# One-hot rows of a routed expert layer in fours, scaled on another engine, and laid out by steps

## What was changed

The steps of the gates' work are counted by the tiles of u0, u1 and u2 (0 to 47), and tables say what is done in which. Four tokens (a quad) share one instruction on VectorE that makes the one-hot rows; the gate is put in by ScalarE, which scales each of the four rows in place. The places' marks are one instruction for all heads, their product with the keys' numbers moves to GpSimd. The quads of block zero lie in steps 7 to 22, two a step, those of block one in steps 27 to 34, four a step. A third activations buffer lets u2 begin before part zero is gated, at steps 39, 41, 43 and 45; the low halves of the gated values take the place of the activations. Removed bodies stand above.

```diff
-STORE_AT = {12 + 2 * i: 1 for i in range(8)} | {27 + i: 1 for i in range(5)}
+ROUTE_AT = {1: 1, 4: 1, 5: 2, **{s: 1 + (s % 3 == 2) for s in range(6, 21)}}
+MARKS_AT = {0: ((0, 0), (0, 1)), 21: ((1, 0),), 22: ((1, 1),)}
+SUMS_AT, TURN_AT = {2: (0, 0), 3: (0, 1), 23: (1, 0), 24: (1, 1)}, {4: 0, 25: 1}
+QUADS, QUADS_AT = S // 4, {}
+for _i in range(16):
+    QUADS_AT[7 + _i] = range(2 * _i, 2 * _i + 2)
+for _i in range(8):
+    QUADS_AT[27 + _i] = range(QUADS // 2 + 4 * _i, QUADS // 2 + 4 * _i + 4)
+STORE_AT = {}
+for _s, _qs in QUADS_AT.items():
+    for _q in _qs:
+        if _q % 4 == 3:
+            STORE_AT[_s + 1] = STORE_AT.get(_s + 1, 0) + 1
+GATE_AT = {0: (7, 9, 11, 13), **{p: (0, 4, 8, 12) for p in range(1, PARTS)}}
...
-        hid_e = [at("hid_e_hi", PH0, [P, PT, S], F32R), at("hid_e_lo", PH0 + 16 * KB, [P, PT, S], F32R)]
-        acts = [at(f"acts{i}", PH0 + (32 + 16 * i) * KB, [P, PT, S]) for i in range(2)]
+        ACTS_AT = [PH0 + 32 * KB, PH0 + 48 * KB, PH0 + 16 * KB]
+        acts = [at(f"acts{i}", a, [P, PT, S]) for i, a in enumerate(ACTS_AT)]
...
-        eq = at("eq", PH0 + 56 * KB, [P, PH, TOPK, TOPK])
+        eq = [[at(f"eq{b}{i}", PH0 + k * KB, [P, PH, TOPK, TOPK]) for i, k in enumerate(ks)] for b, ks in enumerate(((48, 56), (8, 0)))]
...
+        picked = at("picked", PH0 + 16 * KB, [P, NB, 3, NE])
+        by_choice = at("by_choice", PH0 + 29 * KB, [P, 3, S])
+        hot1 = [[at(f"hot1_{b}{i}", PH0 + 2 * i * KB, [P, 4, N_KEYS]) for i in range(n)] for b, n in enumerate((4, 8))]
+        hot2 = [[at(f"hot2_{b}{i}", SCR + (16 + 2 * i) * KB if i < 4 else PH0 + (13 + 2 * i) * KB, [P, 4, N_KEYS]) for i in range(n)]
+                for b, n in enumerate((4, 8))]
+        N_HOT = (4, 8)
+        def hots(q):
+            b = q // (QUADS // 2)
+            return hot1[b][q % N_HOT[b]], hot2[b][q % N_HOT[b]]
+        def hot_freed(q):
+            b = q // (QUADS // 2)
+            return max(q - N_HOT[b] + 1, b * (QUADS // 2))
+        def hot2_ready(q):
+            if q < QUADS // 2:
+                return hot2_pool, q + 1
+            k, j = (q - QUADS // 2) // 4, q % 4
+            return (hot2_pool, QUADS // 2 + 2 * k + j + 1) if j < 2 else (hot2_dve, 2 * k + j - 1)
...
+            def build_g():
+                for step in range(3 * PT):
+                    if step in TURN_AT:
+                        b = TURN_AT[step]
+                        open_bank(4, (turn_in, b + 1))
+                        e.wait_ge(picked_in, b + 1)
+                        turn(4, [picked[:, b, k, :] for k in range(3)]).then_inc(turn_mm, 1)
+                    for q in QUADS_AT.get(step, ()):
+                        open_bank(side_bank(q), (stage_in, q + 1))
+                        e.wait_ge(hot1_act, q + 1)
+                        e.wait_ge(*hot2_ready(q))
+                        first, second = hots(q)
                         for k in range(4):
-                            h = (t4 + k) % N_HOT
-                            last = e.matmul(psum[side_bank(t4 // 4)][:, k * P:(k + 1) * P], hot2[h][:], hot1[h][:],
+                            last = e.matmul(psum[side_bank(q)][:, k * P:(k + 1) * P], second[:, k, :], first[:, k, :],
                                             start=True, stop=True)
                         last.then_inc(hot_mm, 1)
...
                     yield
-            side.add(choices(), rate=2)
+            side.add(build_g())
             u_products(0)
             u_products(1)
-            side.finish()
...
-            def pick_choices(b):
-                g = picked[:, b, 2, :].rearrange("p (h k) -> p h k", h=PH)
-                e.wait_ge(best_in, 2 * b + 1)
+            def exp_of_choices(b):
+                g = picked[:, b, 2, :]
+                e.wait_ge(best_in, b + 1)
                 e.activation(g, g, ACT.Exp).then_inc(pick_exp, 1)
...
+            def build_g():
+                for step in range(3 * PT):
+                    if step in (0, 21):
+                        exp_of_choices(step // 21)
+                    if step in TURN_AT:
+                        b = TURN_AT[step]
+                        e.wait_ge(turn_mm, b + 1)
+                        e.activation(by_choice[:, :, b * P:(b + 1) * P], psum[4][:, 0:3 * P].rearrange("p (k q) -> p k q", q=P),
+                                     ACT.Copy).then_inc(turn_in, 1)
+                    for q in QUADS_AT.get(step, ()):
+                        s, at_t = q // 4 % 2, q % 4 * 4
+                        e.wait_ge(hot_mm, q + 1)
+                        if q >= 8 and at_t == 0:
+                            e.wait_ge(g_out[s], 16 * (q // 8))
                         e.activation(stage[s][:, :, at_t:at_t + 4, :].rearrange("p a t j -> p t a j"),
-                                     psum[side_bank(t4 // 4)][:].rearrange("p (t a j) -> p t a j", t=4, a=PARTS),
+                                     psum[side_bank(q)][:].rearrange("p (t a j) -> p t a j", t=4, a=PARTS),
                                      ACT.Copy).then_inc(stage_in, 1)
...
+                    for q in QUADS_AT.get(step + 1, ()):
+                        e.wait_ge(hot1_in, q + 1)
+                        for k in range(4):
+                            row_k, t = hots(q)[0][:, k, :], 4 * q + k
+                            gated = e.activation(row_k, row_k, ACT.Copy, scale=by_choice[:, 2, t:t + 1])
+                        gated.then_inc(hot1_act, 1)
                     yield
             def gate_hi(p, g):
...
                     e.wait_ge(mm, GEMMS[f"u{PARTS - 1}"].filled[PT - 1])
                 if g == 0 and p == PARTS - 1:
                     e.wait_ge(mm, GEMMS[f"v{PARTS - 3}"].filled[3, 1])
-                e.activation(hid_of[p][0][:, 4 * g:4 * g + 4, :], acts[p % 2][:, 4 * g:4 * g + 4, :], ACT.Copy
+                e.activation(hid_of[p][0][:, 4 * g:4 * g + 4, :], acts[p % 3][:, 4 * g:4 * g + 4, :], ACT.Copy
                              ).then_inc(hid_hi_in, 1)
             def u_products(p, gated):
-                if gated is not None:
-                    gate_hi(gated, 0)
                 for n in range(PT):
+                    if gated is not None and n in GATE_AT[gated]:
+                        gate_hi(gated, GATE_AT[gated].index(n))
                     ahead(f"u{p}", n)
...
+                    if p == 1 and n == 0:
+                        e.wait_ge(picked_in, 1)
+                    if p == 2 and n == 0:
+                        e.wait_ge(turn_in, 2)
+                    if p == 2 and n == 5:
+                        e.wait_ge(hot_mm, QUADS)
+                    half_of(acts[p % 3][:, n, :], f"u{p}", n).then_inc(half_in, 1)
                     if n % 4 == 3:
                         t4 = slice(n - 3, n + 1)
                         e.wait_ge(u_sum, PT * p + n + 1)
-                        e.activation(acts[p % 2][:, t4, :], acts[p % 2][:, t4, :], ACT.Gelu_apprx_tanh).then_inc(u_act, 1)
+                        e.activation(acts[p % 3][:, t4, :], acts[p % 3][:, t4, :], ACT.Gelu_apprx_tanh).then_inc(u_act, 1)
                     side.step()
-                    if gated is not None and n % 4 == 3 and n < 12:
-                        gate_hi(gated, n // 4 + 1)
...
-            side.add(choices(), rate=2)
+            side.add(build_g())
             u_products(0, None)
             u_products(1, None)
-            side.finish()
...
-            def pick_choices(b):
-
-                tot, rec = pick_cols[b]
+            def below_best(b):
                 g = picked[:, b, 2, :].rearrange("p (h k) -> p h k", h=PH)
                 e.wait_ge(dve_step, own.n)
                 e.tensor_tensor(g, best[:, b, :, :], best[:, b, :, 0:1].broadcast_to([P, PH, TOPK]), ALU.subtract
-                                ).then_inc(best_in, 2)
-                if b:
-                    e.wait_ge(picked_in, 1)
+                                ).then_inc(best_in, 1)
+                e.tensor_copy(val[:, b, :, :], idx[:, b, :, :])
                 e.tensor_scalar(half_u[0][:], pos[:, b, :, :], 4, None, ALU.logical_shift_right)
                 e.tensor_scalar(half_u[1][:], pos[:, b, :, :], 15, None, ALU.bitwise_and).then_inc(*own.next())
...
+            def mark_places(b, i):
+                if (b, i) == (1, 1):
+                    e.wait_ge(hot_mm, QUADS // 2)
+                e.wait_ge(dve_step, own.n)
+                e.tensor_tensor(eq[b][i][:], half_u[i][:].unsqueeze(3).broadcast_to([P, PH, TOPK, TOPK]),
+                                row("iota")[:, 0:TOPK].unsqueeze(1).unsqueeze(1).broadcast_to([P, PH, TOPK, TOPK]), ALU.is_equal
+                                ).then_inc(marked, 1)
+            def sum_of_choices(b, i):
+                e.wait_ge(pick_mul, 2 * b + i + 1)
+                e.tensor_reduce(picked[:, b, i, :].rearrange("p (h k) -> p h k", h=PH), eq[b][i][:], AX.X, ALU.add
+                                ).then_inc(*own.next())
+                if i == 0:
+                    return
+                tot, rec = pick_cols[b]
```

(157 more changed lines are left out.)

3 lines of the change are left out of this document (removed).

## What the kernel has to compute

```python
def peer(x, w_pq, sub_k1, sub_k2, u_emb, v_emb):
    ...
    v1, i1 = lax.top_k(s1, PEER_TOPK)          # 8 heads, 128 keys, the best 16
    v2, i2 = lax.top_k(s2, PEER_TOPK)
    cand = (v1[..., :, None] + v2[..., None, :]).reshape(T, PEER_HEADS, PEER_TOPK * PEER_TOPK)
    cidx = (i1[..., :, None] * N_KEYS + i2[..., None, :]).reshape(T, PEER_HEADS, PEER_TOPK * PEER_TOPK)
    sc, sel = lax.top_k(cand, PEER_TOPK)
    eidx = jnp.take_along_axis(cidx, sel, axis=-1)
    gates = jax.nn.softmax(sc, axis=-1)
    ...
        act = jax.nn.gelu(jnp.einsum('cd,ced->ce', xc, u_emb[ic]))
        return jnp.einsum('ce,ced->cd', gc * act, v_emb[ic])
```

## The kernel as it stood

| what | value |
|---|---|
| time, median of 3 | 3383.51 us (3382.53 to 3383.83) |
| profiled execution, its own time | 3385.98 us |
| span of its profile | 3384.2 us |
| TensorE busy | 3301.6 us (98%) |
| VectorE busy | 2078.3 us (61%) |
| ScalarE busy | 1518.6 us (45%) |
| GpSimd busy | 193.6 us (6%) |
| mean granted TensorE clock | 0.991 |

### Its profile

How to read it: one execution, slowest core, us unless ns; L and a number is a source line. 1 busy time by engine, 2 the same in 40 slices (tenths; PEclk the granted TensorE clock), 3 DMA queues, 4 the chain that set the end, 5 groups by cost and what they waited for, 6 DMA issues and landing times.

```text
span 3384.2 us, 42004 instructions
## 1 busy us (share of the span) xinstructions
PE 3301.6 (98%) x17540; PEld 2822.7 (83%) x17540; DVE 2078.3 (61%) x2551; ACT 1518.6 (45%) x1745; POOL 193.6 (6%) x240
## 2 busy tenths in 40 slices
PE   8989998989999999999999999999999999999999
PEld 7878997878888888888888887788898888888887
DVE  7865799965555546464566656456665555545554
ACT  6754443434343434343443454445444444434442
POOL 1000006730000000000000001000000000000000
PEclk9999999999999999999999999999999999999999
DMA  5434445655555555646566554433545455555554
GB/s 210 161 118 169 161 163 162 212 210 205 194 212 186 198 213 186 223 175 224 187 221 227 186 190 175 159 135 131 196 167 198 174 187 187 196 190 186 186 188 173
DMA packets 101933, 628.03 MB, mean 186 GB/s; under 512 B 9712, under 2 KB 26736, under 8 KB 29296
## 3 DMA queue, kind: packets, MB, share of 16 engines
q1 hardware_dynamic: 101744, 625.34, 51.7%
HBM read 606.43 MB, written 18.87 MB: 185 GB/s over the span
## 4 chain that ended last, share of the span: by engine, by line
PE 91%; DVE 4%; ACT 2%; issue 2%; DMA 1%; POOL 0%; SPq 0%; DVEq 0%; ACTq 0%
PE bank L530 29%; PE bank L531 15%; PE bank L471 14%; PE bank L472 14%; PE bank L473 14%; PE bank L538 1%; PE bank L750 1%; DVE w_lo L1610 1%; ACT w_hi L995 1%; PE bank L641 1%; DVE hot L2063 1%; PE bank L592 0%; POOL small L2423 0%; PE bank L890 0%; PE bank L889 0%
## 5 line engine op out<-in xcount | busy, mean ns | idle before, releaser
L1610 DVE TENSOR_TENSOR w_lo<-w_raw,w_hi 128x2048 fp32r<-128x2048 f32 (+1 forms) x552 | 1263.0, 2288 | 920.0 <-ACT w_hi L995 919.8
L530 PE MATMUL bank<-h,w_hi 128*128 128x512 f32 x4224 | 1502.2, 400 | 13.6 <-DVE w_lo L1610 11.3
L995 ACT ACTIVATE w_hi<-w_raw 128x2048 fp32r<-128x2048 f32 (+1 forms) x552 | 1053.8, 1909 | 673.2 <-PE bank L473 513.7
L531 PE MATMUL bank<-h,w_lo 128*128 128x256 f32 x4224 | 1187.3, 281 | 0.0
L530 PEld LDWEIGHTS bank<-h,w_hi 128*128 128x128 f32 x4224 | 796.4, 189 | 208.8 <-issue 10.4
L531 PEld LDWEIGHTS bank<-h,w_lo 128*128 128x128 f32 x4224 | 800.6, 190 | 0.5
L471 PE MATMUL bank<-w_hi,hid_e_hi 128*128 128x512 f32 x896 | 348.9, 389 | 0.0
L472 PE MATMUL bank<-w_lo,hid_e_hi 128*128 128x512 f32 x896 | 348.6, 389 | 0.0
L473 PE MATMUL bank<-w_hi,hid_e_lo 128*128 128x512 f32 x896 | 348.6, 389 | 0.0
L471 PEld LDWEIGHTS bank<-w_hi,hid_e_hi 128*128 128x128 f32 x896 | 168.2, 188 | 35.0
L473 PEld LDWEIGHTS bank<-w_hi,hid_e_lo 128*128 128x128 f32 x896 | 168.2, 188 | 34.9
(11 more groups left out here) (315 smaller groups left out, 3435.3 us busy)
## 6 DMA issues: line engine op xcount, KB each, us to landing
w_raw<-in_u_cols SPq DMA_DIRECT2D x128, 1024.0 KB, 4.8
w_raw<-in_v_rows SPq DMA_DIRECT2D x128, 1024.0 KB, 4.8
w_raw<-in_w_gu SPq DMA_DIRECT2D x88, 1024.0 KB, 4.8
w_raw<-in_w_down SPq DMA_DIRECT2D x44, 1024.0 KB, 4.8
w_raw<-in_w_gate SPq DMA_DIRECT2D x40, 1024.0 KB, 4.8
w_raw<-in_w_dil SPq DMA_DIRECT2D x24, 1024.0 KB, 4.9
w_raw<-in_w_out SPq DMA_DIRECT2D x16, 1024.0 KB, 4.8
w_raw<-in_w_pq SPq DMA_DIRECT2D x16, 1024.0 KB, 4.8
```

The lines of the kernel that those rows point to most:

```text
L530: e.matmul(psum[g.bank[n]][:], hi[:, cut:cut + P], both, start=t == 0, stop=False)
L531: last = e.matmul(psum[g.bank[n]][:, 0:S], lo[:, cut:cut + P], a[:, t, 0, :], start=False, stop=t == g.tiles - 1)
L995: e.activation(w_hi[i % N_SPLIT][:, 0:n], w_raw[i % N_RAW][:, 0:n], ACT.Copy).then_inc(w_hi_in, 1)
L1610: e.tensor_tensor(w_lo[s][:, 0:n], w_raw[i % N_RAW][:, 0:n], w_hi[s][:, 0:n].bitcast(F32), ALU.subtract).then_inc(w_lo_in, 1)
```

## On the chip

Change in run time: +0.95%.

The changed kernel takes 3414.6 us (median of 4, 3413.6 to 3416.56) against 3383.67 us of the kernel before: ratio 1.0095, 95% interval 1.0083 to 1.0107, or 31 us slower. The profiled execution takes 3414.03 us, with a span of 3412.2 us.

A forecast was written before the change was run, and what follows sets the result against it. A ring through in-order ScalarE and VectorE was to bound the gates' stage: 46 us idle, 4 in block one and 4 at the start, 54 in place of 39, so 15 us slower, 3398 us, between 3366 and 3415.

The forecast's parts named there:

- the ring: Gates' stage, ScalarE and VectorE waiting on each other: TensorE idles 3 us in each of steps 7 to 21, 46 us.
- 10.7 us a step: Gates' stage, steps 7 to 21: length of one step through VectorE and ScalarE, against 7.65 us that TensorE needs.
- price of 0.31 us for a scaling in a row: ScalarE in the gates' stage: each of a step's eight scalings costs about 0.31 us, 2.5 us together.
- the sum, 15 us: Whole kernel: 54 us of TensorE idle in place of 39, so 15 us slower, 3398 us.
- the hand-over from the stored gates to the first gating: Gates' stage to third product: it loses its wait for the gates' load; no cost was set for it after the change.
- 54 us after the change: Gates' stage: TensorE's idle time in the changed kernel, from steps 7 to 21, block one and the start.
- block one 4: Eight steps of block one, sixteen scalings each: ScalarE about 10 us full against TensorE's 9.8, 4 us more idle.
- start 4: Start of the gates' stage: about 4 us of TensorE idle.
- 39 before: Windows from 440 to 760 us, kernel before: about 33 us idle and some 6 of lost clock, the most to gain.

## Looking back

### Why the prediction was wrong in size and right in its cause

**The main cause.** The scaling of the one-hot rows on ScalarE closed a ring through two engines that run in order: VectorE makes a step's rows, ScalarE scales them and only then splits the next weight chunk, and VectorE must finish the rest of that chunk, the sum and the searches before it makes the next rows. Neither engine was full (VectorE busy for 65%, ScalarE for 54% of the time from 500 to 680 us), and a step took 10.46 us where TensorE had 7.65 us of work; in the kernel before it took 8.32. With the scaling put behind the next split, and nothing else changed, the step took 7.53 us and the kernel 3357.1 us in place of 3414.6, below the 3381.9 of the kernel before on the same chip. With the scaling taken back to VectorE, which then had more to do, it took 3375.3 us. So the ring alone costs more than the change lost; the rest of the change gains.

**Right: the ring and its size.** The prediction added one quad, eight scalings, `w_hi`, `w_lo`, the sum, the searches and the hand-overs to 10.7 us a step; it measured 10.46. Over the fifteen steps that is 42 us above TensorE's work, where 46 were forecast. Its price of 0.31 us for a scaling in a row was the 0.30 measured (77.5 us for 256). The page "ScalarE: Activation LUTs" of the Trainium skill, in its section "What ACT_TABLE_LOAD costs", gives 186 ns + 0.833 ns a column, 93 ns more for a scale read from a column, and 93 ns of overlap between neighbours; an estimate from that page is 386 ns for one and 293 in a row. By that rule the trace agrees: 392 ns for one, 303 in a row.

**Wrong: the sum, 15 us where 31 were measured.** The step that failed is the list of terms: the hand-over from the stored gates to the first gating was taken as free, and the turn from block zero's rows to block one's had no term. The prediction set 54 us after the change (ring 46, block one 4, start 4) against 39 before, and the 39 counted TensorE's idle time and its lost clock together (busy time times what the granted clock lacked, added over the twenty-microsecond windows). Counted in the same way between 440 and 880 us, 72.7 us were lost after the change and 39.5 before, 33.2 more; the first v product moved by 35.8 (826.6 to 862.4 us). The hand-over, from 800 us on, lost 12.1 us (8.8 of idle, 3.3 of clock). From 500 to 680 us 48.2 were lost (35.9 and 12.3): the ring's 42 and some 6 more at the turn. Block one, up to 800 us, lost 4.5 for the 4 forecast. The start, before 500 us, lost 7.9 for 4, which makes up for the ring's shortfall. So the two missing terms are 18 of the 18.7 us by which the sum fell short.

**Luck: the 54.** TensorE's idle time alone was 54.0 us, the number of the prediction, but made of other parts: 35.9 from 500 to 680 us in place of 46, and 8.8 at the hand-over in place of none. The idle time of the ring is shorter than forecast because TensorE's clock fell in it. After gaps of 4.38 and 4.13 us sixteen gate records took 3.75 us, without a gap 1.78: the lower of the two levels, 1.2 GHz. The slow products did not lengthen a step, which the two other engines set: with the searches of one half between them, VectorE's rows came 9.28, 9.25 and 9.29 us apart, while the gate products in these steps took 3.42, 1.78 and 3.75 us. Where the clock stayed full, TensorE idled instead. Two such windows of the kernel after:

```profile
600.00:620.00 20.00, 16.49 (x104) 14.29 (x102) 12.43 (x32) 10.09 (x22) 14.25 (x18) 1.00 0.52 165
620.00:640.00 20.00, 15.68 (x96) 13.46 (x96) 12.27 (x27) 12.02 (x25) 13.42 (x16) 1.00 0.43 134
```

And with the load of part zero's gates moved two steps later some other steps had the slow products, and the mean step stayed at 10.46 us. With the scaling put behind the split, the clock lost from 500 to 680 us fell from 12.3 to 1.5 us, and the idle time from 35.9 to 4.8.

**The hand-over.** In the kernel before, the twenty microseconds around it (740 to 760 us) lost 9 us of idle and clock, and the prediction let them go with VectorE's wait for the gates' load. The gap moved instead. SyncE's rows show why (start, us, what):

```profile
796.09 0.33 SPq L2527 DMA_DIRECT2D g_part<-expert_gates  x1
796.46 0.43 SPq L2469 DMA_DIRECT2D g_row<-in_g_mix  x1
796.94 16.70 SPq L2462 DMA_DIRECT2D w_raw<-in_u_cols  x3
```

SyncE had waited 9.1 us for the last store and issued no weights; the next chunk then went behind 3 MB of loads, and ScalarE got it only at 809 us (the chain has 12.09 us of that transfer, from 796.94). The third activations buffer freed VectorE of the wait for the gates, and the in-order queue of SyncE kept one. Moving that load two steps later cut the loss from 800 to 880 us from 12.1 to 4.9 us and brought the first v product forward by 6.6 us; VectorE then waited 4.1 us for the gates' load itself, and the whole kernel stayed at 3414.5 us.

**Not foreseen: 8 us given back.** The stage lost 35.8 us and the span only 28.0 (the medians differ by 31, as the profiled execution of the kernel before lay 2.5 us above its median). The stretch of the second layer from the last matmul of the first layer's expert products to the first of the last stage, which the change doesn't touch, took 937.9 us before (1977.2 to 2915.1) and 930.0 after (2013.1 to 2943.1). The idle time in it is alike, 13.9 us in both, and so is the number of records (5111 and 5109); the clock lost in it was 7.7 us before and 3.1 after, and the products run at two paces. A window of 200 us in its gate and up products, kernel before:

```profile
2700.00:2900.00 200.00, 200.00 (x1134) 173.47 (x1133) 119.10 (x126) 92.04 (x107) 0.00 (x0) 1.00 0.53 185
```

and the same products in the kernel after:

```profile
2736.00:2936.00 200.00, 200.00 (x1155) 176.35 (x1154) 120.85 (x127) 93.96 (x109) 0.00 (x0) 1.00 0.53 190
```

TensorE is busy throughout at a clock of 1.00 in both, and does 1134 or 1155 records, 1.9% apart; over the 250 us of these products that is some 4.6 us. In the traces of six kernels, one execution each, the layer took 928.5 to 931.2 us in three and 935.0 to 937.9 in three. Whether the pace goes with the kernel or with the execution can't be told from one trace of each: the kernel before alone took 3375.96 to 3386.45 us in thirteen executions. In these traces it hid the hand-over's gain, and a fifth of the change's loss in the stage.

### What to carry to other kernels

When work moves from a full engine to an idle one, follow the program order of both around one step: if each now waits for the other once a step, the step costs the sum of both engines' parts, not the larger. Put a hand-over behind the work of the step that the other engine waits for, and do the same check for the queue that issues the loads. Price such a ring once, as the step that it gives: a slower clock of TensorE inside it filled idle time here and made no step longer. Give each turn and hand-over between stages a term of its own in the sum, from what it lost before.

### What the runs showed of the hardware

**Short gaps and the clock.** In the ring steps of the changed kernel, gaps of 4.13 and 4.38 us were followed by gate products at half their pace (1.2 GHz in place of 2.4), gaps of 1.05 and 3.10 us were not, gaps of 2.4 us are found with either, and after one of 4.26 us the first eight records took 1.13 us and only the next eight 2.04; the granted clock of the windows from 560 to 600 us was 0.85 and 0.83. In the kernel before, with gaps of 0.3 to 1.6 us in its steps, the granted clock was 1.00 from 540 to 720 us. What sets off the fall is not shown.

**GpSimd and VectorE on the same rows.** The product of marks and numbers went to GpSimd and took 4.9 to 8.8 us each (four of 128x2048). While two of them ran, two of VectorE's `w_lo` took about twice their 2.29 us; this lies in the start that lost 7.9 us. At the turn two of VectorE's row instructions took 5.60 us from 662.10 on, in place of 1.27, while another of these products ran (4.89 us from 662.26). VectorE, then GpSimd, kernel after (start, us, what):

```profile
469.12 2.28 DVE L1608 TENSOR_TENSOR w_lo<-w_raw,w_hi 128x2048 fp32r<-128x2048 f32 x1
...
473.37 4.63 DVE L1608 TENSOR_TENSOR w_lo<-w_raw,w_hi 128x2048 fp32r<-128x2048 f32 x1
477.93 0.41 DVE L1621 TENSOR_TENSOR acts<-bank,acts 128x256 f32<-128x256 f32 x1
478.26 2.27 DVE L2030 TENSOR_REDUCE picked<-eq 128x128 f32<-128x2048 f32 x1
480.45 4.18 DVE L1608 TENSOR_TENSOR w_lo<-w_raw,w_hi 128x2048 fp32r<-128x2048 f32 x1
```

```profile
467.08 15.40 POOL L2425 TENSOR_TENSOR eq<-eq,val 128x2048 f32<-128x2048 f32 x2 [123.23 <-DVE eq L2023]
```

The reduction at 478.26 keeps its 2.27 us, and the `w_lo` at 469.12 its 2.28, though GpSimd had begun; the two others end late. GpSimd waited too: its two products took 15.4 us together, where the shortest of the four took 4.9. The page "SBUF — State Buffer" of the Trainium skill, in its section "SBUF: two separate sides", says that a VectorE operation with two SBUF inputs and a GpSimd operation that reads SBUF share a port pair as "an exclusive lock, not a bandwidth split": who starts first keeps it, the other waits. The trace agrees with that for the reduction, which has one input, and for the doubled `w_lo`; which of the engines held the pair when is not in the records.
